# Second expert product of a two-layer decoder kernel: 11 of 64 pairs of units by seven block products instead of eight

**Profiler page.** The page is one execution under the profiler, slowest core; times in us unless marked ns, Lnnn a source line. Parts: engine busy times, 40 slices in busy tenths (PEclk is TensorE's granted clock), DMA queues, the critical chain, the costliest instruction groups (busy, mean ns, idle before and its releaser), DMA issues.

```text
span 2426.3 us, 43553 instructions
## 1 busy us (share of the span) xinstructions
PE 2402.6 (99%) x17531; PEld 2230.9 (92%) x17531; DVE 1758.5 (72%) x2966; ACT 1398.7 (58%) x2071; POOL 791.9 (33%) x452
## 2 busy tenths in 40 slices
PE   9999999999999999999999999999999999999999
PEld 8999999999999988888898999999999999888887
DVE  6988777498489965555678887865985899655555
ACT  5587664444677754445555966644446777544444
POOL 0011410288898820000000114003888989000000
PEclk9999999999999999999999999999999999999999
DMA  6633345355544455566545333453555444555555
GB/s 249 220 128 123 107 143 194 137 186 183 175 163 158 157 182 191 193 214 241 182 184 205 125 131 108 154 185 136 184 186 173 162 157 159 189 194 195 192 192 172
DMA packets 96678, 419.24 MB, mean 173 GB/s; under 512 B 10848, under 2 KB 11360, under 8 KB 79584
## 3 DMA queue, kind: packets, MB, share of 16 engines
q1 hardware_dynamic: 96480, 416.47, 50.5%
HBM read 415.38 MB, written 1.05 MB: 172 GB/s over the span
## 4 chain that ended last, share of the span: by engine, by line
PE 87%; DVE 4%; ACT 4%; DMA 3%; issue 1%; POOL 1%; SPq 0%; DVEq 0%; ACTq 0%
PE banks L2179 27%; PE banks L389 18%; PE banks L390 17%; PE banks L391 17%; PE banks L2161 3%; DMA xr<-in_xstream 2%; DVE ring_lo L364 1%; PE banks L832 1%; DMA ring<-in_wstream 1%; POOL xr_lo L1838 1%; PE banks L809 1%; PE banks L793 1%; ACT ring_hi L356 1%; ACT xr_hi L1833 0%; PE banks L2020 0%
## 5 line engine op out<-in xcount | busy, mean ns | idle before, releaser
L1833 ACT ACTIVATE xr_hi<-xr 128x1024 fp32r<-128x1024 f32 x512 | 541.0, 1057 | 540.3 <-DMA xr<-in_xstream 538.5
L1838 POOL TENSOR_TENSOR xr_lo<-xr,xr_hi 128x1024 fp32r<-128x1024 f32 x256 | 620.2, 2426 | 388.5 <-ACT xr_hi L1833 387.9
L389 PE MATMUL banks<-featH,xr_hi 128*128 128x256 f32 x2048 | 576.0, 281 | 0.9 <-POOL xr_lo L1838 0.8
L390 PE MATMUL banks<-featL,xr_hi 128*128 128x256 f32 x2048 | 575.7, 281 | 0.0
L391 PE MATMUL banks<-featH,xr_lo 128*128 128x256 f32 x2048 | 575.3, 281 | 0.0
L1838 DVE TENSOR_TENSOR xr_lo<-xr,xr_hi 128x1024 fp32r<-128x1024 f32 x256 | 313.5, 1225 | 302.0 <-ACT xr_hi L1833 301.9
L389 PEld LDWEIGHTS banks<-featH,xr_hi 128*128 128x128 f32 x2048 | 385.8, 188 | 1.7 <-issue 0.9
L391 PEld LDWEIGHTS banks<-featH,xr_lo 128*128 128x128 f32 x2048 | 386.1, 189 | 0.0
L390 PEld LDWEIGHTS banks<-featL,xr_hi 128*128 128x128 f32 x2048 | 385.9, 188 | 0.0
L389 PE MATMUL banks<-featH,ring_hi 128*128 128x256 f32 x1232 | 351.1, 285 | 1.1 <-DVE ring_lo L364 0.8
L390 PE MATMUL banks<-featL,ring_hi 128*128 128x256 f32 x1232 | 346.1, 281 | 0.0
(11 more groups left out here) (372 smaller groups left out, 4147.0 us busy)
## 6 DMA issues: line engine op xcount, KB each, us to landing
xr<-in_xstream SPq DMA_DIRECT2D x512, 512.0 KB, 3.3
ring<-in_wstream SPq DMA_DIRECT2D x128, 1024.0 KB, 4.9
smw<-in_small SPq DMA_DIRECT2D x4, 617.0 KB, 9.8
first<-in_wstream SPq DMA_DIRECT2D x4, 512.0 KB, 6.1
first<-in_wstream SPq DMA_DIRECT2D x2, 1024.0 KB, 8.4
subk<-in_subkeys SPq DMA_DIRECT2D x2, 1024.0 KB, 6.9
x<-in_x SPq DMA_DIRECT2D x2, 512.0 KB, 6.1
big<-in_mix_row SPq DMA_DIRECT2D x4, 256.0 KB, 5.2
```

What stands on the lines that cost most here:

```text
L389: PE.matmul(o, s_hi_lo[0], m_hi_lo[0], start=first, stop=False)
L390: PE.matmul(o, s_hi_lo[0], m_hi_lo[1], start=False, stop=False)
L1833: A.activation(xr_hi[:, m % XR], xr[:, m % XR], ACT.Copy).then_inc(s_xhi, 1)
L1838: (PO if m < NKEY else V).tensor_tensor(xr_lo[:, m % XR], xr[:, m % XR], xr_hi[:, m % XR].bitcast(F32), ALU.subtract).then_inc(s_xlo_pool ...
```

**Old kernel.**

- median of three runs: 2427.1 us (2425.82 to 2427.45)
- profiled execution: 2428.18 us
- its span: 2426.3 us
- mean granted TensorE clock: 0.998
- second product, layer 0: about 867 to 1215 us
- second product, layer 1: about 2073 to 2423 us

**Computes.**

```python
q = (hb @ w_q).reshape(B, PEER_CHUNK, PEER_HEADS, 2, PEER_HALF)
...
g = jax.nn.softmax(sc, axis=-1)
act = jax.nn.gelu(jnp.einsum('bchkd,bcd->bchk', u[eidx], hb).astype(jnp.float32))
return jnp.einsum('bchk,bchkd->bcd', (g * act).astype(hb.dtype), v[eidx])
```

**Patch.** Pairs of units r = 7, 14, 21, 27, 31, 35, 39, 43, 47, 51, 55 (units 2r and 2r+1) leave the plain loop, which keeps 106 units. For such a pair the product is seen as a 2 x 2 block matrix (two token tiles by two units) times a 2 x 2 block matrix (two units by two halves of columns). It is computed with seven block products of 128 x 128 by 128 x 512 in place of eight, each in three passes (Winograd's form of Strassen's method). Three go to result banks 0 to 2 directly; four are summed over all pairs in banks 4 to 7, and DVE adds these to x in combinations at the steps behind the last pair (`seven_sums`).

The method needs sums of blocks: four of V (512 wide) and four of the activations (128 wide), made by DVE and split into high and low parts by ACT and DVE. V of such a pair comes in four loads of 128 x 512 (256 KB) into one of two sets of buffers, `SEVEN_SET`. `SEVEN_AT` = 14, 26, 38, 48, 54, ..., 90 is the step of the plain loop before which a product stands. For pairs with `SHARED` true (0 to 3) the work is spread over steps `SEVEN_AT` - 9 to - 4; for the others (4 to 10) it lies in the step before the previous product and in that product's own step. The next layer's loads are issued at other steps, and its first weights are split at other steps.

```diff
+SEVEN = (7, 14, 21, 27, 31, 35, 39, 43, 47, 51, 55)
+SEVEN_SET = (0, 0, 0, 1, 0, 1, 0, 1, 0, 1, 0)
+PLAIN = tuple(i for i in range(NKEY) if i // 2 not in SEVEN)
+ONE_BY_ONE = len(PLAIN)
+SEVEN_AT = tuple(2 * r - 2 * j for j, r in enumerate(SEVEN))
...
+                unit_at = [acts_at + 4 * i * S for i in range(NKEY)]
+                raw_at, sums_at = (feat_at, unit_at[6]), (feat_at + 4 * KT * S, unit_at[14])
+                high_at, part_at = (hot_at + 4 * 4 * S, unit_at[22]), (unit_at[0], unit_at[36])
...
+                SHARED = tuple(j == 0 or SEVEN_SET[j] == SEVEN_SET[j - 1] or SEVEN_SET[j] not in SEVEN_SET[:j] for j in range(NS))
+                B_HIGH = tuple(SEVEN_AT[j] - 9 if SHARED[j] else SEVEN_AT[j - 1] - 1 for j in range(NS))
+                FIRST_SUMS = B_HIGH
+                LAST_SUMS = tuple(SEVEN_AT[j] - 8 if SHARED[j] else SEVEN_AT[j - 1] - 1 for j in range(NS))
+                SUMS_HIGH = tuple(SEVEN_AT[j] - 7 if SHARED[j] else SEVEN_AT[j - 1] for j in range(NS))
+                B_LOW = SUMS_HIGH
+                A_SUMS = A_HIGH = tuple(SEVEN_AT[j] - 6 if SHARED[j] else SEVEN_AT[j - 1] for j in range(NS))
+                A_SUMS_HIGH = SUMS_LOW = tuple(SEVEN_AT[j] - 5 if SHARED[j] else SEVEN_AT[j - 1] for j in range(NS))
+                A_LOW = tuple(SEVEN_AT[j] - 4 if SHARED[j] else SEVEN_AT[j - 1] for j in range(NS))
...
+                def load_after(j):
+                    if j == 0:
+                        return 1
+                    if SEVEN_SET[j] not in SEVEN_SET[:j]:
+                        return SEVEN_AT[j - 1]
+                    if SHARED[j]:
+                        return SEVEN_AT[j - 1] + 1
+                    return max(SEVEN_AT[j - 1] - 5, max(SEVEN_AT[i] for i in range(j) if SEVEN_SET[i] == SEVEN_SET[j]) + 1)
+                def set_free(j):
+                    return j if SHARED[j] and j else max(j - 1, 0)
...
+                    def b_load(j, piece):
+                        sp.wait_ge(s_xu, past(s_xu) + VU + load_after(j) + piece)
+                        if set_free(j):
+                            sp.wait_ge(s_bmul, past(s_bmul) + set_free(j))
+                        unit = VU + 2 * SEVEN[j] + piece // 2
+                        sp.dma_start(b_raw[SEVEN_SET[j]][:, piece],
+                                     xstream[layer * (2 * NKEY) + unit, :, 512 * (piece % 2):512 * (piece % 2 + 1)]
+                                     ).then_inc(s_bl[SEVEN_SET[j]], 16)
+                    for m in range(XR, VU + ONE_BY_ONE):
                         x_load(sp, m)
-                        if layer + 1 < L:
-                            if m == VU + 72:
+                        done = m - XR + 1 - VU
+                        for j in range(NS):
+                            if 0 <= done - load_after(j) < 4:
+                                b_load(j, done - load_after(j))
+                        if layer + 1 < L and m >= VU:
+                            if m - VU == one_by_one(78):
+                                programs[layer + 1]["vectors"](sp)
+                            elif m - VU == one_by_one(86):
+                                programs[layer + 1]["more_vectors"](sp)
+                            elif m - VU == one_by_one(95):
+                                programs[layer + 1]["load_first"](sp, 1)
+                            elif m - VU == one_by_one(MOVED_AT):
+                                sp.wait_ge(s_bmul, past(s_bmul) + LAST_MOVED)
                                 programs[layer + 1]["gains"](sp)
-                            elif m == VU + 78:
-                                programs[layer + 1]["vectors"](sp)
-                            elif m == VU + 84:
-                                programs[layer + 1]["more_vectors"](sp)
-                            elif m in (VU + 90, VU + 98):
-                                programs[layer + 1]["load_first"](sp, (m - VU - 90) // 8)
-                            elif m == VU + 94:
+                            elif m - VU == one_by_one(MOVED_AT + 4):
+                                programs[layer + 1]["load_first"](sp, 0)
...
+                    def seven(j):
+                        b, unit = SEVEN_SET[j], 2 * SEVEN[j]
+                        q, c = unit // QUARTER, unit % QUARTER
+                        a = [(a_hi[b][:, 2 * n + t, :], acts_lo[q][:, c + n, t * P:(t + 1) * P]) for n, t in ((0, 0), (1, 0), (1, 1))]
+                        sums = [(a_sum_hi[b][:, n, :], a_sum_lo[b][:, n, :]) for n in range(4)]
+                        w11, w21, w22 = [(b_hi[b][:, n, :], b_lo[b][:, at, :]) for n, at in enumerate((0, 2, 3))]
+                        t1, t3, t2, t4 = [(b_hi[b][:, 3 + n, :], b_sum_lo[b][:, n, :]) for n in range(4)]
+                        pe.wait_ge(s_bmade, past(s_bmade) + 3 * j + 3)
+                        for p, w, o in ((a[0], w11, 4), (a[1], w21, 0), (sums[3], w22, 1), (a[2], t4, 2),
+                                        (sums[0], t1, 5), (sums[1], t2, 6), (sums[2], t3, 7)):
+                            PE.matmul(bank[o][:], p[0], w[0], start=o >= 4 and j == 0, stop=False)
+                            PE.matmul(bank[o][:], p[0], w[1], start=False, stop=False)
+                            mm = PE.matmul(bank[o][:], p[1], w[0], start=False, stop=o >= 4 and j == NS - 1)
+                        mm.then_inc(s_bmul, 1)
+                    for i in range(ONE_BY_ONE - TAIL):
+                        if i in SEVEN_AT:
+                            seven(SEVEN_AT.index(i))
                         value(i, 0)
                         value(i, 1).then_inc(s_xu, 1)
-                    for i in range(NKEY - TAIL, NKEY):
+                    for i in range(ONE_BY_ONE - TAIL, ONE_BY_ONE):
                         mm = value(i, 0)
                     mm.then_inc(s_vsum, 1)
-                    for i in range(NKEY - TAIL, NKEY):
...
+                    def b_high(j):
+                        b = SEVEN_SET[j]
+                        act.wait_ge(s_bl[b], past(s_bl[b]) + 64 * (SEVEN_SET[:j].count(b) + 1))
+                        A.activation(b_hi[b][:, 0, :], b_raw[b][:, 0, :], ACT.Copy)
+                        A.activation(b_hi[b][:, 1:3, :], b_raw[b][:, 2:4, :], ACT.Copy).then_inc(s_bhi, 1)
+                    def sums_high(j):
+                        b = SEVEN_SET[j]
+                        act.wait_ge(s_bmade, past(s_bmade) + 3 * j + 1)
+                        A.activation(b_hi[b][:, 3:7, :], b_sum[b][:], ACT.Copy).then_inc(s_bhi, 1)
+                    def a_high(j):
+                        if j == 0:
+                            act.wait_ge(s_xu, past(s_xu) + VU + 6)
+                        b, unit = SEVEN_SET[j], 2 * SEVEN[j]
+                        A.activation(a_hi[b][:].rearrange("p (i t) s -> p i (t s)", i=2), acts[:, unit:unit + 2, :], ACT.Copy
+                                     ).then_inc(s_bhi, 1)
+                    def a_sums_high(j):
+                        b = SEVEN_SET[j]
+                        act.wait_ge(s_bmade, past(s_bmade) + 3 * j + 2)
+                        A.activation(a_sum_hi[b][:], a_sum[b][:], ACT.Copy).then_inc(s_bhi, 1)
...
-                    for i in range(NKEY):
+                    for i in range(ONE_BY_ONE):
                         if i and i % 2 == 0:
                             p_hi_pair(i // 2 + 1)
-                        if layer + 1 < L and i in (100, 108):
-                            programs[layer + 1]["split_hi"](act, (i - 100) // 8)
+                        if layer + 1 < L and i in (one_by_one(116), one_by_one(120)):
+                            programs[layer + 1]["split_hi"](act, i // one_by_one(120))
                         x_hi(act, VU + i + XR - 1)
+                        for j in range(NS):
+                            if i == B_HIGH[j]:
+                                b_high(j)
+                            if i == SUMS_HIGH[j]:
+                                sums_high(j)
+                            if i == A_HIGH[j]:
+                                a_high(j)
+                            if i == A_SUMS_HIGH[j]:
+                                a_sums_high(j)
...
+                    def first_sums(j):
+                        b = SEVEN_SET[j]
+                        w = b_raw[b]
+                        dve.wait_ge(s_bl[b], past(s_bl[b]) + 64 * (SEVEN_SET[:j].count(b) + 1))
+                        dch.link(V.tensor_tensor(b_sum[b][:, 0:2, :], w[:, 1:4:2, :], w[:, 0:2, :], ALU.subtract))
+                    def last_sums(j):
+                        b = SEVEN_SET[j]
+                        w, t = b_raw[b], b_sum[b]
+                        dch.link(V.tensor_tensor(t[:, 2, :], w[:, 3, :], t[:, 0, :], ALU.subtract))
+                        V.tensor_tensor(t[:, 3, :], w[:, 2, :], t[:, 2, :], ALU.subtract).then_inc(s_bmade, 1)
+                    def b_low(j):
+                        b = SEVEN_SET[j]
+                        dve.wait_ge(s_bhi, past(s_bhi) + 4 * j + 1)
```

(56 more changed lines are left out.)

91 lines of the change are left out of this document (65 added, 26 removed).

**Predicted.** TensorE, busy 99% of the span, bounds the kernel; helpers run in order with 2.0 us reserve. Waiting of 28.7 us against 14.9 saved gives +13.8 on 2427.1: 2441 us; forecast case 2430 to 2450, range 2429 to 2456.

**Outcome.** Slower: a run takes 0.93% more time than it did.

The changed kernel takes 2449.08 us (median; 2447.87 to 2451.25 in four runs) against 2426.46 us before (2424.8 to 2427.45): a ratio of 1.0093, 95% interval 1.0081 to 1.0104, 22.6 us slower. The profiled execution took 2447.87 us, its span 2446.1. The forecast was 2441 us.

The account below looks back on a forecast made before the run.

Parts of the forecast that it names:

- The saving, 14.9 us: Second expert product on PE: 11 pairs in 2 layers, 3 matmuls fewer each at 0.2263 us, saves 14.9 us.
- The reserve of 2.0 us: DVE's low part of the next activations ends 2.0 us before PE wants it; work queued ahead in order uses that up.
- Pair 0, 0.6: Steps 5 to 10: DVE's gapless work ends at E(5)+16.9, PE wants it at E(5)+16.3, so 0.6 us late.
- Pairs 1 and 2, 2.8 each: Last slice lands after its copy's step: 1.2 us late, then 0.85 and 0.8 of DVE surplus; 2.8 us each.
- Pair 3, 5.5: Second buffer set, copy two units too early instead of one: 1.2 + 2.7 + 0.85 + 0.8 = 5.5 us a layer.
- Pairs 4 to 10, nothing in layer 0: DVE's 13.5 us beside the last product ends at T+15.2, wanted at T+15.6: fits with 0.4 us to spare.
- moved loads: Next layer's gains and first weights issued later: 13.6 us until the split against 6.1 to landing, so no cost.
- Layer 1, 3 us more for slow landings: Landings of 4.3 us late in layer 1 would add 6.3 us; half taken, 3 us.
- The end, 0.4; late loads, 1.5: DVE's eleven additions in steps 91 to 96 cost 0.4 us a layer; late loads cost 1.5 us in all.
- The waits between DVE's operations, 0.12 us: A DVE operation waiting by semaphore on the one before starts 0.12 us later; the skill's rule would make it free.
- The landing of slices: 256 KB slice loads of V land 3.8 us after issue, bounds 3.4 and 4.9; the skill's fit gives 2.6 us.
- Rival A: All added work fits in DVE's idle time and PE never waits: 14.9 us gained, 2412 us; chance 0.11.

Follow-up runs that it names:

- e4: Changed kernel with the seven-block products alone, without slice loads, copies, sums and low parts, reading the next plain unit's operands; 2409.53 us, ratio 0.9932 to the kernel before.
- e9: e6 with DVE's work spread thinner: last low parts later, and for pairs 4 to 10 also the sums' low parts one step later; 2434.43 us, ratio 1.0035.
- e11: e6 with DVE's heavy work for the pairs moved to even steps, right behind a pair's activations; 2416.62 us, ratio 0.9958 to the kernel before.
- e5: Changed kernel with 16 more matmuls before plain unit 42 in each layer, keeping PE busy during its wait there; 2450.12 us, ratio 1.0094 to the kernel before.
- e3: Changed kernel with three sets of loads for the next layer issued three units later; 2447.12 us, ratio 1.0086 to the kernel before.
- e6: Changed kernel with pair 3's slice loads six units earlier and those of pairs 1 and 2 one unit earlier; 2428.83 us, ratio 1.0011 to the kernel before.
- e12: e11 with the next layer's three sets of loads 3, 3 and 8 units later, at steps issuing no slice; 2413.09 us, ratio 0.9948 to the kernel before.
- e7: Changed kernel with the low parts of V and of its block sums made by GpSimd instead of DVE; 2564.98 us, ratio 1.0566 to the kernel before.

**Why the prediction was right, and where a step and its sizes were off.**

The direction, the mechanism and the places in pairs 0 to 3 held; in pairs 4 to 10 one step failed. The loss came out at 22.6 us for 13.8 forecast, since 36.5 us of waiting came in where 28.7 were summed. Of the 7.8 us between them, 3.4 lie in pairs 1 and 2, 3.3 in pair 3, and 5.4 in pairs 4 to 10 (9.9 us, where 4.5 had been set aside for slow and late landings). The other way, 4.3 us were not lost: the sum put its waits on top of the 6.7 us that the kernel before had, and pair 0 and the end together have 4.4 in place of 8.7. That errors partly cancelled is luck, and the measured time lies close to the upper edge of the forecast's 2430 to 2450.

- *The saving, 14.9 us.* Right, by e4: 4.75 us a product.
- *The reserve of 2.0 us, and all of it in order.* It holds in every run that moved DVE's work or the slices: e9 put 2.2 us in front of the activations in pairs 4 to 10 and lost, e11 has all low parts of the sums behind them and won.
- *Pair 0, 0.6.* 0.97 and 1.02 measured; in e4, without the work, the same stretch has 0.79 and 0.05. The size can't be told closer than that.
- *Pairs 1 and 2, 2.8 each.* 3.5, 3.5, 4.25, 3.4. The two surplus waits were sized right: 0.48 and 0.47 in brackets, 0.8 each with what a restart adds. The mis-sized term is the first wait: 1.2 forecast, 1.45, 1.49, 1.84 and 1.41 in brackets, and 1.7 to 2.1 as the stretch loses it. I had priced a wait at what DVE is late and left out the 0.3 us that PE loses around each wait. Redone, the second surplus comes to 6.15 in a beat of 5.44, so 0.7 and not 0.8. Pair 1 of layer 1 has another shape: its wait of 1.84 is followed by 1.6 us at the lower clock and by no surplus wait.
- *Pair 3, 5.5.* 7.5 and 6.8. The single wait was forecast at 3.9 and is 4.2: the slice was copied 4.0 us after the unit before it ended where I took 3.8, and the restart comes on top. What stood behind it, 0.85 + 0.8, measured 3.0 in layer 0, of which 2.4 is PE at the lower clock. I had not foreseen that clock; e5 shows that about half of it lies over work that DVE had to catch up with anyway.
- *Pairs 4 to 10, nothing in layer 0.* This is where a step failed, that of the *moved loads* ("Nothing: the product covers it"). I checked whether the moved pieces land in time for their own split, which they do, and not what they do to the unit loads issued beside them. The pieces had been moved onto the moments at which slices go out, and 3.9 us reached PE before product 8. With the loads at other steps (e3) no unit there lands after more than 4.3 us, and the stretch has 0.55. How much of a late landing reaches PE is another matter: 4.03 us before product 9 in e6, nothing of note in e9. The sign "between units 50 and 90 few waits in layer 0" did not hold either. Apart from this one, the 0.4 us to spare was a little too generous: 1.08, 0.64 and 0.55 in stretches 5 to 7, from single waits of 0.1 to 0.6.
- *Layer 1, 3 us more for slow landings.* It didn't happen: the median there is 3.2, where the earlier trace rows had 4.3, and pairs 4 to 10 lose 2.2 us with a reserve that had not shrunk; that this is near the 3 is luck. Why that half had 4.3 in the trace of before stays open.
- *The end, 0.4; late loads, 1.5.* At the end 1.40 and 1.02 against 1.24 and 0.98 in e4, so about 0.1. The late loads are the collision above: 1.5 was too low, as it came from landings in a trace that had no slices beside the units and the next layer's loads.
- *The waits between DVE's operations, 0.12 us.* Confirmed. Timeline of DVE after, the 128-wide sums; the second doesn't wait for the first, the third and fourth wait for the one before:
```profile
1013.02 0.29 DVE L2585 TENSOR_TENSOR a_sum<-acts 128x128 f32<-128x128 f32 x1
1013.23 0.29 DVE L2586 TENSOR_TENSOR a_sum<-acts 128x128 f32<-128x128 f32 x1
1013.55 0.29 DVE L2587 TENSOR_TENSOR a_sum<-a_sum,acts 128x128 f32<-128x128 f32 x1
1013.87 0.29 DVE L2588 TENSOR_TENSOR a_sum<-acts,a_sum 128x128 f32<-128x128 f32 x1
```
  0.21 without, 0.32 with. The Trainium skill, "VectorE: DVE Perf Modes", section "The DRAIN you can't avoid", would have the two alike; the measurement decides.
- *The landing of slices.* 3.5 us median and 2.5 at least, where the prediction's estimate from the Trainium skill was 2.6 and the rows' own value 3.8: the median is nearer to the rows. In the Trainium skill, "DMA: Bandwidth & Descriptors", the fit of 2.0 us plus bytes over 436 GB/s stands in the section "Anatomy of one DMA — SWDGE (gpsimd) path" and was measured on loads issued from GpSimd; these are issued from SyncE, mostly right behind a full load.
- *DVE's busy time, +150.* It is +128.7. The text's own 5.9 us a pair gives 130; the 150 was not worked out with care. ACT's is +37.1 for 45.
- *Rival A.* Wrong for this kernel, but the time it named, 2412 us, is e12's to 1 us. The average idle time was there; the changed kernel's order did not reach it.

**What to carry to other kernels.**

Where helper engines run a fixed order ahead of a busy TensorE, price an added operation by where it stands: measure the reserve of the next operation that TensorE wants, and put added work directly behind that operation, never between the arrival of its input and it. Issue a load so that it lands before the step that copies it, since the copy holds all that is queued behind it, and keep extra loads away from the moments at which others leave, or leave the order room for the late landing. An idle engine is room only if its work doesn't hold the busy one.

**What the runs showed of the hardware.**

- A VectorE operation with two SBUF inputs was held until the end of a like one on GpSimd that ran already: 4.69 us for 0.29, and 116 us on the kernel (e7).
- Unit loads that leave just behind a group of a unit, a slice and a load of 0.6 to 1 MB took 6.1 to 9.2 us at the longest in each of six executions, where the median of all is 3.3. In the changed kernel the mean over that stretch was 223 GB/s, about 400 at the peaks. Single loads with nothing beside them took 5.65 us now and then (e3, e11).
- The granted clock fell to 0.5 behind idle times of PE of 4.2 us, of 1.84 (layer 1), of 1.99 (e6) and of 2.13 (e3, e11), but not behind one of 3.33 or several of 1.4 to 1.5: the length of the wait alone doesn't tell. It stayed low for 4 to 5 us. A fall costs less than its own length where another engine is the one behind (pair 3, e5); at the end of layer 0 in e3 and e11 it came on top of the wait, 1.6 us.
